# Unread products of the unit matrix in front of TensorE's long waits

**Trace summary.** One profiled execution on the slowest core, in us unless ns is written; L12 is line 12 of the kernel. 1 busy time (PEld: TensorE's weight loads), 2 busy tenths in 40 slices (PEclk: granted clock), 3 DMA queues, 4 the chain that ended last, 5 costly groups with the idle time before them and its releaser, 6 DMA issues. The chain is left out here.

```text
span 2928.0 us, 36790 instructions
## 1 busy us (share of the span) xinstructions
PE 2651.3 (91%) x14853; PEld 2221.0 (76%) x14853; DVE 1660.1 (57%) x2710; ACT 1133.0 (39%) x1487; POOL 55.2 (2%) x108
## 2 busy tenths in 40 slices
PE   7978887999999999779999999889789887889997
PEld 3867776888888888545689899667688885677775
DVE  4887774466677765333357567455555552244633
ACT  4236755332212233574343223256322213345632
POOL 0100000000000000000000000000000000000000
PEclk9998979999999999999999999989799998999998
DMA  6640001223343332110034443112200001211232
GB/s 235 191 135 15 15 15 72 94 87 94 124 143 100 103 105 83 65 34 8 1 121 132 149 125 124 64 65 72 68 15 15 15 1 44 79 47 61 69 99 77
DMA packets 61946, 231.55 MB, mean 79 GB/s; under 512 B 6865, under 2 KB 9553, under 8 KB 61138
## 3 DMA queue, kind: packets, MB, share of 16 engines
q1 hardware_dynamic: 46802, 174.68, 18.2%
q0 software_dynamic: 14976, 54.53, 6.0%
HBM read 227.08 MB, written 2.10 MB: 78 GB/s over the span
## 5 line engine op out<-in xcount | busy, mean ns | idle before, releaser
L368 DVE TENSOR_TENSOR w_lo<-w_raw,w_hi 128x1024 fp32r<-128x1024 f32 (+4 forms) x284 | 346.7, 1221 | 451.6 <-ACT w_hi L328 448.9
L328 ACT ACTIVATE w_hi<-w_raw 128x1024 fp32r<-128x1024 f32 (+4 forms) x284 | 297.7, 1048 | 226.4 <-PE late_acc L449 87.2
L449 PE MATMUL mid_acc<-mid_h_hi,w_hi 128*128 128x258 f32 x832 | 279.4, 336 | 1.5 <-DVE mid_od_fq L626 1.0
L449 PE MATMUL mid_acc<-mid_h_hi,w_lo 128*128 128x258 f32 x832 | 279.0, 335 | 0.0
L449 PE MATMUL mid_acc<-mid_h_lo,w_hi 128*128 128x258 f32 x832 | 277.1, 333 | 0.0
L449 PE MATMUL late_acc<-late_h_hi,w_hi 128*128 128x258 f32 x704 | 199.2, 283 | 0.0
L449 PE MATMUL late_acc<-late_h_hi,w_lo 128*128 128x258 f32 x704 | 198.4, 282 | 0.0
L449 PE MATMUL late_acc<-late_h_lo,w_hi 128*128 128x258 f32 x704 | 197.6, 281 | 0.0
L449 PEld LDWEIGHTS mid_acc<-mid_h_hi,w_hi 128*128 128x128 f32 x832 | 157.3, 189 | 19.3 <-issue 2.4
L449 PEld LDWEIGHTS mid_acc<-mid_h_lo,w_hi 128*128 128x128 f32 x832 | 157.5, 189 | 18.6 <-issue 1.2
L449 PEld LDWEIGHTS mid_acc<-mid_h_hi,w_lo 128*128 128x128 f32 x832 | 156.8, 188 | 16.1
(11 more groups left out here) (565 smaller groups left out, 6401.9 us busy)
## 6 DMA issues: line engine op xcount, KB each, us to landing
w_raw<-in_up SPq DMA_DIRECT2D x88, 512.0 KB, 3.6
mid_side_raw<-in_ada_t POOLq DMA_DIRECT2D x48, 512.0 KB, 3.9
w_raw<-in_down SPq DMA_DIRECT2D x32, 704.0 KB, 4.0
qvz_side_raw<-in_ada_t POOLq DMA_DIRECT2D x32, 512.0 KB, 4.0
w_raw<-in_dn_qkv SPq DMA_DIRECT2D x25, 512.0 KB, 3.2
late_side_raw<-in_ada_t POOLq DMA_DIRECT2D x24, 512.0 KB, 4.0
w_raw<-in_da SPq DMA_DIRECT2D x18, 512.0 KB, 3.3
w_raw<-in_ev_qvz SPq DMA_DIRECT2D x16, 512.0 KB, 3.7
```

The costliest lines, as they stand in the source:

```text
L328: nc.scalar.activation(K.whi[:, g % 2, 0:width], K.raw[:, g % 2, 0:width], ACT.Copy).then_inc(K.hi_done, 1)
L368: nc.vector.tensor_tensor(K.wlo[:, g % 2, 0:width], K.raw[:, g % 2, 0:width], K.whi[:, g % 2, 0:width].bitcast(F32), ALU.subtract).then_in ...
L449: last = nc.tensor.matmul(self.acc[i % len(self.acc)][:, at:at + width], left[:, j, cols], right[k][:, moving:moving + width], start=(k == ...
```

**Old kernel.**

| | before |
|---|---|
| median of 3 runs, us | 2927.12 |
| lowest to highest, us | 2926.65 to 2928.96 |
| the profiled execution's own time, us | 2929.82 |
| its span, us | 2928.0 |
| TensorE busy, us (share) | 2651.3 (91%) |
| VectorE busy, us (share) | 1660.1 (57%) |
| ScalarE busy, us (share) | 1133.0 (39%) |
| mean granted TensorE clock | 0.954 |

**Reference program.**

```python
# first block, even layer (hgrn2 beside a chunk MLP); odd layer (Fourier mix beside latent attention)
pl, pc = hl @ w_in, hc @ w_in
def step(state, inp):                          # gla_chunked: q, k, v, decay of one chunk
    ...
    out = einsum(qc * exp(b), state) + einsum(scores, vc)
    new_state = exp(b_last) * state + einsum(kc * exp(b_last - b), vc)
...
# second block
h = rms_norm_2(x, norm_w[l]) * (1.0 + scale[:, None]) + shift[:, None]
proj = h @ w_in[l]
qkv = causal_dwconv_silu(concat([qa, ka, va]), conv_w[l])
o_a = gated_delta_rule(q_dn, k_dn, v_dn, g, beta)
y_a = (rms_norm_2(o_a, dn_norm_w[l]).reshape(b, s, DN_WIDTH) * silu(za)) @ w_proj_a[l]
...                                            # dilated window attention, three groups
merged = sigmoid(ga) * y_a + sigmoid(gb) * y_b
x = x + gate[:, None] * (merged @ w_out[l])
return rms_norm_2(x, final_norm_w)
```

**Modification.** A helper, `keep_busy`, issues `n` products of the unit matrix by itself into PSUM columns that are free at that point and that nobody reads. It is called in front of waits of TensorE, or at the end of TensorE's program in a block. In three places the wait that frees the PSUM columns comes first and the other wait moves behind the products.

```diff
+
+    def keep_busy(self, out, n):
+        for _ in range(n):
+            self.nc.tensor.matmul(out, self.ident[:, :], self.ident[:, :], start=True, stop=True)
...
-def product(K, name, w, n, kt, rhs_hi, rhs_lo, t0, T, on_act, on_dve, nxt, extra="", side=None, rms_of=None):
+def product(K, name, w, n, kt, rhs_hi, rhs_lo, t0, T, on_act, on_dve, nxt, extra="", side=None, rms_of=None,
+            busy=0):
+    nc = K.nc
+        unread = c.enter_context(nc.psum_tensor(f"{name}_unread", [P, 512], F32))[:, 0:P] if busy else None
...
                 weave([], f.pe(pe))
+                if busy:
+                    K.keep_busy(unread, busy)
...
                     last.then_inc(total, 1)
+                elif hi is not None:
+                    K.keep_busy(ps[:, 0:P], 30)
...
         pj = c.enter_context(nc.psum_tensor("pj_ps", [P, 1024], F32))
-        turn_ps = [c.enter_context(nc.psum_tensor(f"st_turn{j}", [P, 512], F32))[:, 0:8] for j in range(2)]
+        turn = [c.enter_context(nc.psum_tensor(f"st_turn{j}", [P, 512], F32)) for j in range(2)]
+        turn_ps, unread = [t[:, 0:8] for t in turn], turn[0][:, P:2 * P]
...
                 weave(order, flow.pe(pe), turn_pe(pe))
+                K.keep_busy(unread, 20)
...
+    BUSY_KEYS = {0: 10, 4: 18, 5: 2, 7: 18, 8: 2, 9: 9, 10: 8, 11: 8}
...
         def turn_keys(n):
-            pe.wait_ge(self.ends, n + 1)
+            self.K.keep_busy(self.ps_u[:, 0:P], self.BUSY_KEYS.get(n, 0))
+            pe.wait_ge(self.ends, n + 1)
...
         def scores(n, half):
+            if n == 0 and half == 0:
+                self.K.keep_busy(self.ps_s[0][:, 0:P], 18)
...
                 if a == 0:
+                    pe.wait_ge(self.logged, 2 * g + 2)
+                    K.keep_busy(self.ps[:, 0:P], (12, 6, 0, 4)[g])
...
             yield
-            pe.wait_ge(self.squared, h + 1)
+            self.K.keep_busy(self.ps[h % 2][:, 0:P], (0, 8, 5, 3)[h])
+            pe.wait_ge(self.squared, h + 1)
...
                         weave(order, f.pe(pe), r.pe(pe))
+                        pe.wait_ge(r.logged, H - 1)
+                        K.keep_busy(r.ps[H % 2][:, 0:P], 12)
...
                 weave(order, *[f.pe(pe) for f in flows], norms.pe(pe))
+                pe.wait_ge(ff.flows[3].rooted, 1)
+                K.keep_busy(rms_ps[:, 0:P], 6)
...
         rms_ps = c.enter_context(nc.psum_tensor("late_rms_ps", [P, 1024], F32))
+        unread = c.enter_context(nc.psum_tensor("late_unread", [P, 512], F32))[:, 0:P]
...
                 weave(order, *[f.pe(pe) for f in flows])
+                K.keep_busy(unread, 12)
...
         self.ps_t = c.enter_context(nc.psum_tensor("dq_ps_t", [P, LAT], F32))
+        self.unread = c.enter_context(nc.psum_tensor("dq_unread", [P, 512], F32))[:, 0:P]
...
             if i >= Q and i % Q == 0:
+                self.K.keep_busy(self.unread, 7)
...
             yield
+        self.K.keep_busy(self.unread, 20)
...
                 weave(order, p.flow.pe(pe), p.norm_pe(pe), p.gates_pe(pe))
+                K.keep_busy(p.unread, 14)
...
             def _(pe):
+                K.keep_busy(bank[1][2][:, 0:P], 10)
...
             for r in range(2):
+                if u == 0 and r == 0:
+                    K.keep_busy(self.ps_o[:, 0:P], (12, 9, 4)[g])
...
             product(K, "pgb", A["gate_b"], DT, DT, h_hi, h_lo, 0, LAT, [(0, sigmoid_b), (2, upper)],
-                    [(0, gate_b), (2, lower)], (A["w_out2"], DT), "used summed_up in_upper in_lower")
+                    [(0, gate_b), (2, lower)], (A["w_out2"], DT), "used summed_up in_upper in_lower", busy=9)
```

**Predicted.** TensorE, busy for 2651.3 of 2928.0 us, was taken to set the end. A clock gain of 68 x 0.65 x 0.85 = 38 us, less about 4 us of overruns, gave 34 us: 2893 us, range 2862 to 2921 us.

**Effect.** New time over old: 0.9954, so close to no change.

| | before | after |
|---|---|---|
| median, us (6 runs each) | 2927.97 | 2915.47 |
| lowest to highest, us | 2926.65 to 2929.61 | 2907.68 to 2920.96 |
| the profiled execution's own time, us | 2929.82 | 2907.68 |
| its span, us | 2928.0 | 2905.9 |
| TensorE busy, us (instructions) | 2651.3 (14853) | 2669.2 (15473) |

The ratio is 0.9954, with a 95% interval of 0.994 to 0.9969: 12.5 us faster at the medians. The profiled execution is the fastest of the six of the changed kernel. Their granted clock goes from 0.978 in it to 0.971 in the slowest, and their time with it, so its gain of 22 us is above the median's.

The account below looks back on a forecast made before the run.

Parts of the forecast that it names:

- the first term: Waits that get fillers: 38 us gained, from 68 us of missing clock times 0.65 kept times 0.85 on the path.
- the second's error: The second term is the time given back by fillers that overrun their TensorE wait, forecast at about 4 us.
- TensorE runs real work at 0.50 after its long waits, and unread products keep the clock: After waits, as at the second block's first product (1906.3 to 1912 us), TensorE runs at 0.50; fillers keep two thirds of 68 us.
- Fillers that overrun their wait give back about 4 us: At TensorE's filled waits, unread products running past the wait's end were to cost about 4 us of the gain.
- A product costs about 0.09 us, all of them 28 us: Some 310 unread 128x128 products, at eleven per us, cost about 28 us of TensorE, nearly all inside over 200 us of waits.
- 38 us of gain from the clock: Over the waits that get fillers, 68 x 0.65 x 0.85 = 38 us gained by real work at full clock.
- VectorE and ScalarE hold up the end in the recurrence, so 15% is lost: In some recurrence stretches VectorE and ScalarE set the end, so only 85% of the kept clock lies on the path.
- Thirty products fill 3 us, so a wait of 15 us will still see the clock fall: Thirty fillers last about 3 us: the clock still falls in a 15 us wait, but not in waits of 3 to 7 us.
- The rival, 2940 us by overruns: Fillers end early and the clock falls, or 130 of 310 overrun by 0.1 us each: 2940 us; chance of slower 0.08.

**Why the prediction was right in direction and far too high in size.**

The forecast was 2893 us, 34 us faster; the change brought 12.5 us (2915.47 us, ratio 0.9954, 0.994 to 0.9969). The main cause of the small gain is that 86 of the 310 unread products stand behind the wait they were to fill. They leave it empty and then delay the real work. Moved ahead of their waits (65 of them with another PSUM bank to write to, as the wait frees the first one), the same products make the kernel 0.9885 of the time before, 32.5 us faster. In the forecast's own sum, 38 - 4 = 34 us became 54 - 32 = 22 us in the profiled execution, and 12.5 us at the median; the first term was too low, so part of the second's error was hidden.

- **TensorE runs real work at 0.50 after its long waits, and unread products keep the clock.** Right. The time at the lower clock went from 269 to 128 us and the mean clock from 0.954 to 0.978; with the products cut to two columns it was 0.948, and with none 0.953.
- **"Fillers that overrun their wait give back about 4 us."** This is the step that failed. In the trace the overruns cost 25.6 us at seven places of the recurrence and 6.4 us in the second block's norms, eight times as much. The real work behind them won most of it back by its clock: with the 65 products of the recurrence left out the ratio was the same 0.9954, with them ahead of the wait 0.9891. So they brought nothing where the forecast counted a gain. The trace of before already held the answer: the recurrence's wait in front of the key transposes, 21.1 us in eight waits, was released by line 1277, the state's `update`. The change puts the products after `wait_ge(updated)` and ahead of `wait_ge(ends)`, which had been signalled by then: no idle time follows them. The forecast counted all these products as inside the wait because they are near it.
- **A product costs about 0.09 us, all of them 28 us.** Wrong. Eleven was the count of instructions that touch a window of 1 us; about nine start in it, and a float32 product is two instructions, so it costs 0.23 us at full clock. In the changed kernel's trace the products take about 85 us. The waits they were meant for were shorter than forecast as well: TensorE's idle time at these points of the kernel before is 109 us and not over 200. Inside a wait the products cost nothing, but their size made the overruns dear, and cut to two columns, which bring no clock, they made the kernel 39 us slower than before.
- **38 us of gain from the clock.** Too low. Outside the places of overrun the profiled execution, the fastest of six, gained 54 us, and products of 128 columns made the kernel 53 us faster than products of two. Real work that ran at the lower clock fell from 196 to 66 us in the traces, half of which is 65 us. Some of the 54 us can't be put down to products nearby: 5.6 us lie between 2400 and 2440 us of the kernel before, where none was added, and where the same work had a mean clock of 0.74 before and 0.90 after.
- **VectorE and ScalarE hold up the end in the recurrence, so 15% is lost.** Not the limit: with the 65 products of the recurrence inside their wait, its later part became 10.3 us shorter than before, where the change had made it 4.9 us longer.
- **Thirty products fill 3 us, so a wait of 15 us will still see the clock fall.** The outcome is right, the size is not: thirty filled 6.9 us. At the start of the second block 42 products were added, they ended at 1898 us, the clock fell at 1902 us, and the first real work ran at 0.50 for 6 us as before.
- **The rival, 2940 us by overruns.** Products that push back the real work are what happened; the rival priced this at 13 us where 32 were measured, and coupled it with a full loss of the clock that did not come.

With the 65 products of the recurrence left out instead of moved, the ratio stayed at 0.9954. At the place where eighteen of them stand, real work had run at 0.50 for 6 us after the wait before the change, and then the unread products did so for most of their 6.9 us (mean clock 0.57). Either brought the clock up again, so unread work behind the wait only took the place of real work in the slow stretch.

**What to carry to other kernels.**

Work that is to keep a clock up belongs ahead of the wait that ends last, so look in the waits for the line that released it and set the filler before that very semaphore; if its output buffer is what the wait frees, give it another buffer. Then check in the new trace that the idle time stands after the filler and not in front of it. Price a filler by the time that a group of the same type and shape took, not by the count in a window, and expect the gain of a changed clock to vary between executions: here they spread over 13 us.

**What the runs showed of the hardware.**

- Unread float32 products of two columns take as long as those of 128 (4.73 and 4.63 us for twenty at full clock). Yet the granted clock was 0.71 with the one and 0.97 with the other over the same stretch, though TensorE was busy for 54.11 of 60 us at 0.71. In front of the second block it stayed at 0.50 through 12.00 us of two-column products without a gap, and was 1.00 in 6.00 us of those with 128. A busy TensorE in a profile, its weight loads included, is no sign of a full clock.
- With the clock kept in one place, it can fall in another. By 1300 us of the kernel before, the profiled execution of the change had gained 7.2 us; 3.3 us were lost again by 1476 us, where the change adds nothing. Some 1.7 us of this is a longer wait for VectorE's part of the weights (2.94 us instead of 1.27), the rest is real work behind it at 0.50, where the kernel before was at full clock.
